# Both MLPs of a two-layer block in units of two weight tiles instead of one

**Profile.** The page is one execution under the profiler, slowest core; times in us unless marked ns, Lnnn a source line. Parts: engine busy times, 40 slices in busy tenths (PEclk is TensorE's granted clock), DMA queues, the critical chain, the costliest instruction groups (busy, mean ns, idle before and its releaser), DMA issues.

```text
span 974.2 us, 13373 instructions
## 1 busy us (share of the span) xinstructions
PE 966.7 (99%) x5130; PEld 825.1 (85%) x5130; DVE 681.6 (70%) x1163; ACT 590.4 (61%) x1042; POOL 66.9 (7%) x80
## 2 busy tenths in 40 slices
PE   9999999999999999999999999999999999999997
PEld 6887788888888898888888888888888888988886
DVE  5887776665667789666665688778767554877564
ACT  6777755454456897645454467547876555684443
POOL 1323110000000242000000000000011000000000
PEclk9999999999999999999999999999999999999999
DMA  9753445555555445555555456455543544335551
GB/s 362 310 194 133 180 173 190 220 179 210 174 202 182 150 159 195 186 181 190 220 179 210 173 204 247 170 178 194 190 171 105 193 147 164 135 130 210 177 191 44
DMA packets 27119, 180.33 MB, mean 185 GB/s; under 512 B 2992, under 2 KB 3888, under 8 KB 6320
## 3 DMA queue, kind: packets, MB, share of 16 engines
q1 hardware_dynamic: 26336, 176.98, 50.7%
q0 software_dynamic: 288, 2.10, 0.5%
q10 hardware_dynamic: 432, 0.39, 0.1%
HBM read 178.41 MB, written 1.05 MB: 184 GB/s over the span
## 4 chain that ended last, share of the span: by engine, by line
PE 99%; DMA 1%; DVE 0%; ACT 0%; SPq 0%; issue 0%; DVEq 0%
PE bank L356 17%; PE bank L294 16%; PE bank L296 16%; PE bank L295 16%; PE bank L362 9%; PE bank L328 9%; PE bank L336 4%; PE bank L385 2%; PE bank L509 1%; PE bank L525 1%; PE bank L390 1%; PE bank L630 1%; PE bank L559 1%; PE bank L570 1%; DMA front<-in_front 1%; PE bank L684 0%
## 5 line engine op out<-in xcount | busy, mean ns | idle before, releaser
L1398 DVE TENSOR_TENSOR lo<-raw,hi 128x1024 fp32r<-128x1024 f32 x316 | 373.6, 1231 | 20.1 <-ACT hi L868 19.9
L868 ACT ACTIVATE hi<-raw 128x1024 fp32r<-128x1024 f32 x316 | 318.5, 1052 | 99.8 <-PE bank L296 97.9
L356 PE MATMUL bank<-X,hi 128*128 128x512 f32 x720 | 177.6, 391 | 0.0
L356 PEld LDWEIGHTS bank<-X,hi 128*128 128x128 f32 x720 | 134.7, 188 | 26.1
L899 ACT ACTIVATE bt<-bank 128x256 f32<-128x256 f32 x137 | 52.1, 383 | 142.4 <-PE bank L362 80.0
L1411 DVE TENSOR_TENSOR zr<-bank,bt 128x256 f32<-128x256 f32 x64 | 27.2, 424 | 108.1 <-ACT bt L899 108.1
L294 PE MATMUL bank<-hi,zh 128*128 128x512 f32 x256 | 100.0, 390 | 0.0
L296 PE MATMUL bank<-hi,zl 128*128 128x512 f32 x256 | 99.8, 390 | 0.0
L295 PE MATMUL bank<-lo,zh 128*128 128x512 f32 x256 | 99.6, 389 | 0.0
L362 PEld LDWEIGHTS bank<-X,lo 128*128 128x128 f32 x720 | 92.3, 191 | 3.5
L362 PE MATMUL bank<-X,lo 128*128 128x256 f32 x720 | 93.4, 283 | 0.0
(11 more groups left out here) (351 smaller groups left out, 1539.9 us busy)
## 6 DMA issues: line engine op xcount, KB each, us to landing
raw<-in_w SPq DMA_DIRECT2D x64, 1024.0 KB, 4.8
raw<-in_rin SPq DMA_DIRECT2D x8, 1024.0 KB, 4.7
raw<-in_wk SPq DMA_DIRECT2D x4, 1024.0 KB, 11.2
raw<-in_wq SPq DMA_DIRECT2D x4, 1024.0 KB, 9.6
raw<-in_wo SPq DMA_DIRECT2D x4, 1024.0 KB, 4.7
raw<-in_mk SPq DMA_DIRECT2D x4, 1024.0 KB, 4.7
raw<-in_mv SPq DMA_DIRECT2D x4, 1024.0 KB, 4.8
raw<-in_rout SPq DMA_DIRECT2D x4, 1024.0 KB, 4.7
```

The costliest lines, as they stand in the source:

```text
L356: return PE.matmul(bank[banks[j]][:, :], wh[:, c:c + P], x[:, k_, :, :].rearrange("p a b -> p (a b)"), start=k_ == 0, stop=j == 1 and k_ = ...
L868: ACTE.activation(high_, raw[u_ % RAW][:, c], ACT.Copy).then_inc(hi_cut, 1)
L1398: DVE.tensor_tensor(low_, raw[u_ % RAW][:, c], high_.bitcast(F32), ALU.subtract).then_inc(lo_cut, 1)
```

**Old kernel.**

| what | value |
|---|---|
| time, median of 3 runs (lowest to highest) | 975.96 us (975.57 to 976.2) |
| the profiled execution: time, span | 975.47 us, 974.2 us |
| PE (TensorE) matmul busy | 966.7 us, 99% |
| PE weight loads busy | 825.1 us, 85% |
| DVE busy | 681.6 us, 70% |
| ACT busy | 590.4 us, 61% |
| share of the chain that ended last: PE | 99% |
| granted TensorE clock | 0.9 or more of full speed in all 40 slices |
| HBM | 184 GB/s over the span |
| longest waits of PE | 1.3 us on POOL and 1.0 us on ACT, both outside the MLPs |

**Reference program.**

```python
def sq_relu_mlp(h, w1, w2):                      # h: (1, 256, 1024), after rmsnorm
    z = jax.nn.relu(jnp.einsum('bsd,df->bsf', h, w1))     # w1: (1024, 4096)
    return jnp.einsum('bsf,fd->bsd', z * z, w2)           # w2: (4096, 1024)
...
    h = h + sq_relu_mlp(rmsnorm(h, norm_mlp[layer]), mlp_w1[layer], mlp_w2[layer])
```

**Modification.** The w1 tiles of an MLP are taken in pairs, and so are the w2 tiles: the order of tiles is w1 0, w1 1, then w1 i, w1 i+1, w2 i-2, w2 i-1 for i = 2, 4 to 14, and at the end w2 14, w2 15. For the pairs from i = 2 on, `two_by_part` does the four blocks of the two w1 tiles in banks 4 to 7: 31 matmuls with hi, then 32 with lo, then the last one with hi. `zh` and `zl` get a fourth buffer. The loops of ACT and DVE follow the new order of tiles, each with the same calls at a w1 tile and at a w2 tile as before.

```diff
--- before.py
+++ after.py
@@ -34,10 +34,10 @@
 
 
 def mlp_plan(n):
-    out = [(f"w1_{n}", 0)]
-    for i in range(1, 16):
-        out += [(f"w1_{n}", i), (f"w2_{n}", i - 1)]
-    return out + [(f"w2_{n}", 15)]
+    out = [(f"w1_{n}", 0), (f"w1_{n}", 1)]
+    for i in range(2, 16, 2):
+        out += [(f"w1_{n}", i), (f"w1_{n}", i + 1), (f"w2_{n}", i - 2), (f"w2_{n}", i - 1)]
+    return out + [(f"w2_{n}", 14), (f"w2_{n}", 15)]
 
 
 def plan():
@@ -205,8 +205,8 @@
     bo = slot("bo", 6, [D], off=4096)
     zf = [slot(f"zf{i}", 5, [S], off=1024 * i) for i in range(4)]
     zr = [slot(f"zr{i}", 6, [S], off=1024 * i) for i in range(4)]
-    zh = [slot(f"zh{i}", 7, [2, S], F32R, off=2048 * i) for i in range(3)]
-    zl = [slot(f"zl{i}", 10, [2, S], F32R, off=2048 * i) for i in range(3)]
+    zh = [slot(f"zh{i}", 7, [2, S], F32R, off=2048 * i) for i in range(4)]
+    zl = [slot(f"zl{i}", 10, [2, S], F32R, off=2048 * i) for i in range(4)]
     hn = slot("hn", 8, [2, D])
     u, gF = slot("u", 9, [2, D]), slot("gF", 14, [D])
     XW = S + 3
@@ -374,6 +374,34 @@
             high(1, NC - 1).then_inc(done[1], 1)
             tile_end[t] = full[name, 2 * i + 1]
 
+        def two_by_part(name, i, x):
+
+            blocks = [(i + e, j, 4 + 2 * e + j) for e in range(2) for j in range(2)]
+            done = [fill((name, 2 * u_ + j), b) for u_, j, b in blocks]
+
+            def high(u_, j, b, k_):
+                t = T_OF[name, u_]
+                p.wait_ge(hi_cut, cut_at(t, k_ // 4))
+                c = k_ * 256 + j * 128
+                return PE.matmul(bank[b][:, :], hi[t % HIS][:, c:c + P], x[:, k_, :, :].rearrange("p a b -> p (a b)"),
+                                 start=k_ == 0, stop=b == 7 and k_ == NC - 1, skip_group_check=True)
+
+            for u_, j, b in blocks:
+                for k_ in range(NC - 1 if b == 7 else NC):
+                    high(u_, j, b, k_)
+            for n, (u_, j, b) in enumerate(blocks):
+                t = T_OF[name, u_]
+                for k_ in range(NC):
+                    p.wait_ge(lo_cut, cut_at(t, k_ // 4))
+                    c = k_ * 256 + j * 128
+                    m = PE.matmul(bank[b][:, 0:S], lo[t % RAW][:, c:c + P], x[:, k_, 0, :], start=False,
+                                  stop=b != 7 and k_ == NC - 1, skip_group_check=True)
+                if b == 7:
+                    m = high(u_, j, b, NC - 1)
+                m.then_inc(done[n], 1)
+                if j:
+                    tile_end[t] = full[name, 2 * u_ + 1]
+
         def cols_as_ready(name, i, x, banks, split):
 
             t = T_OF[name, i]
@@ -605,14 +633,16 @@
             half("mk", fill_i, 0, M2, 7)
             turned_x(f"mlp{n}", h, h_added, 8 * n)
             half("mk", fill_i, 1, M2, 6)
-            for i in range(17):
+            for i in range(0, 18, 2):
                 if i == 0:
                     cols_as_ready(f"w1_{n}", 0, X2, (4, 5), f"mlp{n}")
+                    cols_by_part(f"w1_{n}", 1, X2, (6, 7))
                 elif i < 16:
-                    cols_by_part(f"w1_{n}", i, X2, (6, 7) if i == 1 else (4, 5))
+                    two_by_part(f"w1_{n}", i, X2)
                 if i > 0:
-                    p.wait_ge(z_low, 32 * n + 2 * i)
-                    rows(f"w2_{n}", i - 1, 16, zh[(i - 1) % 3], zl[(i - 1) % 3])
+                    for u_ in (i - 2, i - 1):
+                        p.wait_ge(z_low, 32 * n + 2 * u_ + 2)
+                        rows(f"w2_{n}", u_, 16, zh[u_ % 4], zl[u_ % 4])
 
         mlp(0, 0)
         half("mk", 1, 0, M2, 7)
@@ -1030,19 +1060,17 @@
             second("mk", 2 * m)
             x_highs(name, "norm_mlp", 8 * n)
             second("mk", 2 * m + 1)
-            for i in range(17):
-                if i < 16:
-                    at_tile(f"w1_{n}", i)
+            for i, (name, t) in enumerate(mlp_plan(n)):
+                at_tile(name, t)
+                if name == f"w1_{n}":
                     for j in range(2):
-                        second(f"w1_{n}", 2 * i + j)
+                        second(name, 2 * t + j)
                     for j in range(2):
-                        c = 2 * i + j
+                        c = 2 * t + j
                         a.wait_ge(z_made, 32 * n + c + 1)
-                        if i >= 3:
-                            a.wait_ge(*tile_end[T_OF[f"w2_{n}", i - 3]])
-                        ACTE.activation(zh[i % 3][:, j, :], zf[c % 4][:, :], ACT.Copy).then_inc(z_high, 1)
-                if i > 0:
-                    at_tile(f"w2_{n}", i - 1)
+                        if t >= 4:
+                            a.wait_ge(*tile_end[T_OF[f"w2_{n}", t - 4]])
+                        ACTE.activation(zh[t % 4][:, j, :], zf[c % 4][:, :], ACT.Copy).then_inc(z_high, 1)
 
         mlp(0, 0)
         ACTE.preload_act_table_set(LOGS)
@@ -1557,9 +1585,9 @@
             joined(mk[:, 2 * m + 1, :], "mk", 2 * m + 1)
             lo_to(2 * (T_OF["mk", m] + HIS))
             inverse_square(name, 8 * n)
-            for i in range(17):
-                if i < 16:
-                    lo_to(2 * (T_OF[f"w1_{n}", i] + 2))
+            for name, i in mlp_plan(n):
+                if name == f"w1_{n}":
+                    lo_to(2 * (T_OF[name, i] + 2))
                     for j in range(2):
                         c = 2 * i + j
                         key = (f"w1_{n}", c)
@@ -1570,12 +1598,12 @@
                     for j in range(2):
                         c = 2 * i + j
                         d.wait_ge(z_high, 32 * n + c + 1)
-                        if i >= 3:
-                            d.wait_ge(*tile_end[T_OF[f"w2_{n}", i - 3]])
-                        DVE.tensor_tensor(zl[i % 3][:, j, :], zf[c % 4][:, :], zh[i % 3][:, j, :].bitcast(F32),
+                        if i >= 4:
+                            d.wait_ge(*tile_end[T_OF[f"w2_{n}", i - 4]])
+                        DVE.tensor_tensor(zl[i % 4][:, j, :], zf[c % 4][:, :], zh[i % 4][:, j, :].bitcast(F32),
                                           ALU.subtract).then_inc(z_low, 1)
-                if i > 0:
-                    at_tile(f"w2_{n}", i - 1)
+                else:
+                    at_tile(name, i)
 
         mlp(0, 0, "wo")
         lo_to(2 * (T_OF["mk", 1] + 2))
```

**Outcome.** Run time went up by 2.6%.

The changed kernel takes 1001.05 us (median of 5 runs, 1000.36 to 1001.4) against 975.57 us for the kernel before in the same runs: 1.026 times as long, 95% interval 1.0249 to 1.0271. The median lies 0.05 us above the upper end of the predicted range, and 5.55 us above the predicted time.

The account below looks back on a forecast made before the run. The prediction took TensorE to bound the MLPs and counted no gain; 14 waits of 1.4 us make 19.6 us, and its sum 975.96 + 19.5 gives 995.5 us, range 988 to 1001.

Parts of the forecast that it names:

- That TensorE's work would not get less: TensorE in the MLPs: every matmul is kept, so next to nothing leaves the path; no gain counted.
- That TensorE would wait for lows once in a unit: MLP units: first w2 tile's lows follow the first w1 tile's whole z work; TensorE waits about 1.4 us, 14 times.
- The way to about 975 us: MLP units: VectorE reaches the first w2 tile's lows before the four blocks end; about 975 us, the same 0.05.
- The size of that wait: Per MLP unit: first half of lows ready at about 12.45 us, TensorE done at 11.08; about 1.4 us.
- That there would be no second wait: MLP units: the second w2 tile's lows come about half a microsecond before they are wanted, so no wait.

**Why the prediction was right on the direction and the place, but 5.55 us short, just outside its range.**

In this part a unit is two w1 tiles and then two w2 tiles on TensorE, the lows are the low parts of the weights, which VectorE makes, and the z work is what ScalarE and VectorE do with a full bank, up to `zh` and `zl`.

**That TensorE's work would not get less: right.** All matmuls are kept, and nothing was to be had from fewer changes between kinds of matmul. With every new wait taken out of the changed kernel, a unit of four tiles took 21.99 us against 22.01 us for two rounds of the kernel before, and the whole kernel 975.43 us, a ratio of 0.9997 with an interval of 0.9987 to 1.0007.

**That TensorE would wait for lows once in a unit: right, and this is the main cause.** The prediction said that VectorE now makes the lows of a unit's first w2 tile only after the z work of the unit's first w1 tile, and that TensorE waits for them. The profile after shows 14 waits for those lows, 19.3 us of idle time, each 1.38 us and each worth 1.61 us of a unit's length (23.62 against 22.01 us). With nothing changed but the place of the lows of both w2 tiles in VectorE's program, ahead of the z work, the kernel took 978.16 us in place of 1001.05: 22.9 us of the 25.5 us. The same order put alone into the kernel before, in every second round and without any units, took it from 976.38 to 1052.37 us in one run of each, with 14 waits of 3.5 us. There a w1 tile's second bank is full just when the w2 tile behind it is wanted, and the first matmul came 3.69 us late; in a unit two more blocks of low matmuls lie between, and it came 1.55 us late, so they hide 2.1 us of the same chain. (The rest of the 76 us is a lower clock behind each of the longer waits, 1.67 us at the one looked at.) The way to about 975 us that the prediction named, that VectorE reaches these lows before the four blocks of the w1 tiles end, did not come about: they started at 171.43, and TensorE could have gone on at 171.25.

The Trainium skill ("PSUM — Partial Sum Buffer", section "Engine vs sequencer instructions") says that the queues of ScalarE and VectorE are strictly first in, first out. The trace agrees: VectorE is idle for 9.28 us ahead of the z work of a unit and takes nothing up in that time that stands behind it, though ScalarE had made the `hi` that the lows need by 162.4 us, and the lows start at 171.43.

**The size of that wait: the term was too small.** The prediction had the first half of the lows ready 12.45 us after the unit's start (its own steps add up to 12.43), and TensorE going on at once: 1.4 us per unit, 19.6 in all, of which its last sum takes 19.5. Each step up to there held. ScalarE's copy of the second bank started 169.30 - 160.16 = 9.14 us into the unit, as forecast; the lows started at 11.27, as forecast. But the first matmul behind them started at 172.80, 12.64 us in, 0.2 us after the half was done, and the next one followed it after 0.30 us and not 0.227. The step from VectorE to TensorE was put at nothing, though the same 0.2 us had been counted between TensorE and ScalarE. So a unit lost 1.61 us and not 1.4, 14 x 1.61 = 22.5 us in all.

**Left out of the sum: a wait at the head of each MLP's first unit.** The prediction had no term for the banks. The new function waits for all four banks before its first matmul, and bank 7 was just filled by w1 tile 1. That start came 1.3 us late in both MLPs, 2.6 us. With the wait for each bank put at its own block and nothing else changed, the kernel took 997.87 us, 3.2 us less; the same edit on top of the moved lows was worth 2.7 us (978.16 to 975.43). (What the 0.6 us beyond the two starts are was not isolated; a wait early in the kernel, outside the MLPs, also differs between the profiles, 1.2 against 0.2 us.) Together 22.5 + 2.6 = 25.1 us, where the forecast had 19.5 and the measured loss is 25.5; what the last 0.4 us are is not shown. The forecast added its 19.5 to 975.96 us, and the kernel before took 975.57 us in these runs: its loss is 6.0 us short, its time 5.55.

**That there would be no second wait: right, but only behind the first.** With the lows of the first w2 tile alone moved ahead, the kernel took 985.08 us and not 978.16: TensorE then waited for the lows of the second w2 tile, and each unit was 0.5 us longer than two rounds before. The first wait had covered that one.

**What to carry to other kernels.**

When work is regrouped on the engine that bounds a kernel, write down for each helper engine what now stands ahead of each thing that the bound engine will ask for: a producer that works in program order and has a long wait ahead of the next operand delays it, however idle it is (VectorE was busy 68% of the span here). Making the lows one tile earlier at both w1 tiles of a unit took back 22.9 us, and waiting for each bank where it is first written took back the other 2.7. Count a handoff (0.2 us here) on every step between engines, the last one to the bound engine too, and look at the first pass of a new loop apart, since its buffers come from another piece of code.

**What the runs showed of the hardware.**

A wait of TensorE can cost more than its length. With the lows late in every second round of the kernel before, TensorE was idle for 3.5 us in 14 places. After one of these waits the granted clock of the next 2 us was 0.53 and of the 2 us after that 0.62: matmuls of 512 columns then followed one another at 0.43 us (232.56 to 232.99), the half rate, 1.2 GHz of 2.4, and 0.227 us at the full one. That was 1.67 us on top of the 3.69 us by which the next matmul was late, and all 14 waits had such a loss (1.65 to 1.72 us, one 2.8). The fall did not always come with the wait: behind the wait that ended at 497.17 us four matmuls still followed at the full rate, for 1.0 us, before the half rate began. After the 1.38 us of idle time in the changed kernel the clock stayed at the full rate (granted clock 1.00 in the 4 us behind one such wait), and only the first matmul was 0.07 us longer. The Trainium skill ("TensorE: Matmul & The Clock Gate", section "Wait — 56ns, not 53.3ns?") gives 426.7 ns from start to start for 512 columns at the low clock, and 215.7 ns at the high one. The trace agrees at the low clock (0.43 us). At the high clock it does not: these float32r matmuls follow one another at 227 ns, and the measurement decides.
